# Overflow expert weights gathered in two parts, with the weight table in DRAM split into a gate/up table and a down table

## The chip, the cores and the metric

One Trainium2 chip, all 8 cores, one program on each; no core waits for another. Each core has five instruction streams: TensorE (PE), ScalarE (ACT), VectorE (DVE), GpSimd (POOL) and SyncE (SP). DMAs are issued by SP (hardware queue q1) and by POOL (software queue q0: it alone casts and takes row indices); both queues feed the same 16 DMA engines of the core. The metric is the time in microseconds of the slowest core, as the median of several executions.

## The reference

Two layers over 2 x 8192 tokens of 1024 features (16 meta tokens in front of each sequence). Layer 0 mixes with a short convolution, layer 1 with windowed attention; each is followed by a mixture of experts, which is the part that matters here:

```python
def hierarchical_moe(xn, rg_w, rg_b, re_w, re_b, w_gate, w_up, w_down):
    ...   # top-1 of 4 groups, then top-2 of the 8 experts inside it; combine has 2 nonzeros per row
    for e in range(N_EXPERTS):                      # 32 experts
        hdn = jax.nn.silu(t @ w_gate[e]) * (t @ w_up[e])        # 1024 -> 256
        out = out + (hdn * combine[:, e:e + 1]) @ w_down[e]     # 256 -> 1024
    return out.reshape(shape)
```

## The kernel before, in words

Each core owns 2048 tokens (2176 in layer 0, with the halo) and runs five phases: convolution with routing, experts of layer 0, attention with routing, experts of layer 1, final norm. Routing scatters each token's row into `xs` in DRAM, in two slots (top-2). An expert owns 160 slots; rows beyond them go to overflow slots.

An expert phase (`phase_moe`) is a list of units worked off in a fixed order, `SEQS[l]`: 32 main units "m" (160 tokens of one expert) and 33 (layer 0) or 31 (layer 1) overflow units "o" (128 tokens). The number of overflow units is the worst case; which expert one belongs to is computed on the chip (`overflow_dve`), and a unit that isn't needed has row indices beyond the table, so that its gathers move nothing. The units are computed all the same. The order is m0 m1 o0 o1 m2 o2 m3 o3 ..., alternating but for two places in layer 0 where two overflow units follow each other.

A unit k has these steps, with one queue order per engine written out by hand:

- `XT_pe`: 8 transposes of the token rows (L979), three units ahead.
- `GU_pe`: 32 matmuls with gate and up weights (L1016), one unit ahead of DN. Waits for the weights of its unit, part 0. Counts "gate" and "up".
- `DN_pe`: 4 or 8 matmuls with the down weights (L1040). Waits for the weights, part 1. Counts "down".
- PE's order is GU(k+1), XT(k+3), DN(k).

Weights: main units have three buffers (`arena[:, 0..2]`), overflow units two (`arena[:, 3]` and `wov`), each 6144 columns of bf16: gate and up 0 to 4095, down 4096 to 6143. A main unit's weights come in two parts (`load_w`, L585, from the f32 table `wcat` with a cast, on POOL's queue; or `load_copied`, L591, from the bf16 copy `wb`, on SP's queue, for 15 experts of layer 0 and 18 of layer 1). The copies are made earlier (`copy_w`, L578). An overflow unit's weights come by one indirect gather of 128 rows x 6144 from `wcat` (`load_wo`, helper line L159), issued by POOL.

POOL's order, unit after unit: the token gather of a later overflow unit (`load_xo`, L159, waits for "turn" of the unit whose buffer it takes); then for a main unit `load_w(i + 3, 0)` after "up" and, if the next unit is no overflow unit, part 1 after "down" (else it is kept as `late`); for an overflow unit i `load_wo(i + 2)`, which waits for "down" of unit i, then the `late` part 1, then the scatter of the unit's output to `ys` (L163) after "y67".

Of the kernel before, what the change touches and what calls it, by code (L numbers as in the profile page):

```python
# [23 lines left out]
NE = 32  # L24
# [57 lines left out]
            self.eng.wait_ge(sem, n)  # L82


SOFT = {"x", "win", "wout", "zero", "sc", "sd", "cp", "w", "xo", "wo", "yo", "wk", "wv", "ya", "yb", "cs", "tab", "wq", "woa", "fy"}


COPIED = [[0, 1, 2] + [e for e in range(5, NE, 2) if e not in (13, 23)], [0, 1, 2] + list(range(3, NE, 2))]
PIECE = 128 * 6144 // 3

def build_program():
    nc = bass.Bass("TRN2", target_bir_lowering=False)

    def din(name, shape, dt=F32):
        return nc.dram_tensor(name, list(shape), dt, kind="ExternalInput").ap()
# [16 lines left out]
    kbias_d = din("kbias", [128, 3 * NKB])  # L112
    wr_d = din("wr", [2, D, 36])
    rb_d = din("rb", [2, 128, 36])
    wcat_d = [din("wcat%d" % l, [NE * 128, 6144]) for l in range(2)]
    cst_d = din("cst", [128, NCST])
    triu_d = din("triu", [128, 128])
    outT = nc.dram_tensor("outT", [D, OWN], F32, kind="ExternalOutput").ap()
    xs = nc.dram_tensor("xs", [NSLOT, D], U16).ap()
    ys = nc.dram_tensor("ys", [NSLOT, D], I32).ap()  # L120
    wb_d = [nc.dram_tensor("wb%d" % l, [NE * 128, 6144], BF16).ap() for l in range(2)]

    with ExitStack() as es:
        made, spare, start = {}, [], {}
# [1 line left out]

        def S(name):
            if name not in made:
                fresh = name.rstrip("0123456789") in SOFT or not spare
                if name.startswith(("fy", "wx")):  # L130
                    made[name] = loaded.pop()
                else:
                    made[name] = es.enter_context(nc.semaphore(name)) if fresh else spare.pop()
            return made[name]

        def retire_loads(names, n):
# [135 lines left out]
        def go(l, j):  # L272
            return j + NOV[0] * l
# [296 lines left out]

        def copy_w(l, x):

            i, a = x // 3, PIECE * (x % 3)
            e = COPIED[l][i]
            if x % 3 == 0:
                pool.wait_ge(S("cp%d%d" % (l, i % 4)), 48 * (i // 4))
            dst, src = [w[l][e * 128:(e + 1) * 128, :].rearrange("p f -> (p f)")[a:a + PIECE] for w in (wb_d, wcat_d)]
            nc.gpsimd.dma_start(out=dst, in_=src).then_inc(S("cp%d%d" % (l, i % 4)), 16)  # L578

        PART = [slice(0, 4096), slice(4096, 6144)]  # L580
# [1 line left out]
        def load_w(l, e, part):  # L582

            g, cols = gm(l, e), PART[part]
            nc.gpsimd.dma_start(out=arena[:, g % 3, cols], in_=wcat_d[l][e * 128:(e + 1) * 128, cols]).then_inc(S(("w%d", "wx%d")[part] % (g % 3)), 16)  # L585

        def load_copied(l, e, part):

            g, i, cols = gm(l, e), COPIED[l].index(e), PART[part]
            sp.wait_ge(S("cp%d%d" % (l, i % 4)), 48 * (i // 4 + 1))  # L590
            nc.sync.dma_start(out=arena[:, g % 3, cols], in_=wb_d[l][e * 128:(e + 1) * 128, cols]).then_inc(S(("wc%d", "wd%d")[part] % (g % 3)), 16)  # L591

        def weights_at(l, e, part):

# [22 lines left out]
        def phase_conv():  # L617
            with ExitStack() as st:
# [233 lines left out]
                retire_loads(["x%d" % ti for ti in range(NT0)], 16)  # L852

        def phase_moe(l):
            with ExitStack() as st:
# [22 lines left out]
                def wait_weights(kind, i, part):  # L878
                    if kind == "m":
                        name, n = weights_at(l, i, part)  # L880
                        pe.wait_ge(S(name), n)
                    else:
                        pe.wait_ge(S("wo%d" % (go(l, i) % 2)), 16 * (go(l, i) // 2 + 1))


                def load_x(e):
# [34 lines left out]
                    pool.wait_ge(S("turn"), turn_id[("o", l, j - 5)] + 1 if j >= 5 else 0)  # L921
                    gather(xo[g % 5][:].bitcast(U16), o_rx[l][:, j:j + 1], xs[:], NSLOT - 1).then_inc(S("xo%d" % (g % 5)), 16)

                def load_wo(j):
                    g = go(l, j)
                    pool.wait_ge(S("down"), unit_o[(l, j - 2)] + 1 if j >= 2 else 0)
                    gather(w_of("o", j), o_rw[l][:, j:j + 1], wcat_d[l][:], NE * 128 - 1).then_inc(S("wo%d" % (g % 2)), 16)

                def moe_pool():
                    for name, n in rows_landed(l):  # L930
                        pool.wait_ge(S(name), n)
                    for i in range(5):
                        mm = nc.gpsimd.memset(xo[i][:].bitcast(F32), 0.0)
                    mm.then_inc(S("cleared"), 1)
                    pool.wait_ge(S("cleared"), l + 1)
                    pool.wait_ge(S("table"), 3 * l + 1)
                    for j in range(5):
                        load_xo(j)
                    for j in range(2):
                        pool.wait_ge(S("table"), 3 * l + 2 + go(l, j) % 2)  # L940
                        load_wo(j)
                    late = 0
                    for k in range(K):
                        for kk in (0, 1, 2, 3) if k == 0 else (k + 3,):
                            if kk < K and seq[kk][0] == "o" and seq[kk][1] + 5 < J:
                                load_xo(seq[kk][1] + 5)
                        kind, i = seq[k]
                        if kind == "m":
                            if i + 3 < NE and i + 3 not in COPIED[l]:
                                pool.wait_ge(S("up"), G0 + k + 1)  # L950
                                load_w(l, i + 3, 0)
                                if k + 1 < K and seq[k + 1][0] == "o" and seq[k + 1][1] + 2 < J:
                                    late = i + 3
                                else:
                                    pool.wait_ge(S("down"), G0 + k + 1)
                                    load_w(l, i + 3, 1)
                        else:
                            g = go(l, i)
                            if i + 2 < J:
                                load_wo(i + 2)  # L960
                            if late:
                                load_w(l, late, 1)
                                late = 0
                            pool.wait_ge(S("y67"), G0 + k + 1)
                            scatter(ys[:], o_rx[l][:, i:i + 1], yo[g % 2][:].bitcast(I32), NSLOT - 1).then_inc(S("yo%d" % (g % 2)), 16)
# [799 lines left out]
def prep_shared(inp):  # L1765
# [30 lines left out]
    for l in range(2):  # L1796
        wg = inp["w_gate"][l].reshape(NE, 8, 128, 256).transpose(0, 2, 1, 3).reshape(NE * 128, 2048)
        wu = inp["w_up"][l].reshape(NE, 8, 128, 256).transpose(0, 2, 1, 3).reshape(NE * 128, 2048)
        wd = inp["w_down"][l].reshape(NE, 2, 128, D).transpose(0, 2, 1, 3).reshape(NE * 128, 2048)
        S["wcat%d" % l] = f(np.concatenate([wg, wu, wd], axis=1))  # L1800
    cst = np.zeros((128, NCST), np.float32)

    def put(key, v):
# [62 lines left out]
```

## Time and profile before

| | |
|---|---|
| median of 3 executions | 1780.65 us (1757.41 to 1788.09) |
| profiled execution | 1759.29 us; span of its slowest core 1757.5 us |
| spans of the 8 cores | 1726.7 to 1757.5 us |
| granted TensorE clock | 0.843 to 0.847 on all cores |
| busy, slowest core (core 3) | PE 72%, DVE 48%, ACT 42%, POOL 42% |
| q0 (POOL) | 58800 packets, 178.10 MB, 56.0% of 16 engines |
| q1 (SP) | 50004 packets, 134.33 MB, 22.4% of 16 engines |
| expert phases on core 3 | about 425 to 795 us and 1319 to 1655 us |

MB and GB/s of the profile count what is written: a load with a cast from f32 to bf16 reads twice that.

### The profile page before, as it was taken

What the parts mean: (1) busy time and instruction counts of PE and PEld (TensorE: products, weight loads), DVE (VectorE), ACT (ScalarE), POOL (GpSimd) and SP (SyncE); (2) the same over time, 40 slices, a digit from 0 to 9 for tenths busy, and PEclk for the clock granted to TensorE, in tenths of its full rate; (3) what the DMA queues carried; (4) which work ended last, traced back from release to release, by engine and by line L of the source; (5) the groups of instructions that cost most, each with busy time, mean ns of one, the idle gap of its engine ahead of it and who ended that gap; (6) DMA issues with size and microseconds to landing.
All of it is one profiled execution on the core that took longest, in us unless ns stands there. A gap on an engine that the chain in (4) does not pass through costs nothing.

```text
span 1757.5 us, 34125 instructions; the slowest of 8 cores (1726.7 to 1757.5 us)
## 1 busy us (share of the span) xinstructions
PE 1257.3 (72%) x11490; PEld 964.0 (55%) x11490; DVE 848.1 (48%) x1947; ACT 746.4 (42%) x1197; POOL 738.6 (42%) x920
## 2 busy tenths in 40 slices
PE   2898899963576976872568786778726877888553
PEld 2787788853464765651335564554524655666442
DVE  2567576655222222221357778777652322322277
ACT  2454354431232432332367766666412333333253
POOL 2011423234232433314687667664242333333387
PEclk8999899976798998985778888888857999999855
DMA  9998987982799898979877544445446899999695
GB/s 167 241 149 189 163 125 125 174 144 84 165 244 228 212 255 191 223 202 200 168 137 142 112 121 99 88 85 98 106 181 146 222 248 248 248 265 254 207 316 189
DMA packets 108973, 314.60 MB, mean 179 GB/s; under 512 B 36803, under 2 KB 47427, under 8 KB 98388
## 3 DMA queue, kind: packets, MB, share of 16 engines
q0 software_dynamic: 58800, 178.10, 56.0%
q1 hardware_dynamic: 50004, 134.33, 22.4%
q8 instruction: 96, 1.57, 0.4%
q14 instruction: 73, 0.60, 0.1%
HBM read 566.13 MB, written 163.58 MB: 415 GB/s over the span
## 4 chain that ended last, share of the span: by engine, by line
PE 38%; DMA 23%; DVE 15%; issue 11%; POOL 8%; ACT 4%; DVEq 1%; POOLq 0%; ACTq 0%; SPq 0%
DMA sb_arena<-wcat,sb_o_rw 11%; PE psb L1016 9%; PE psb L682 7%; DMA sb_wov<-wcat,sb_o_rw 6%; PE psb L1040 5%; PE psb L386 4%; PE psb L1360 3%; DMA ys<-sb_yh 3%; PE psb L694 2%; PE psb L979 2%; DMA sb_arena<-w_in 2%; POOL sb_xq L1273 2%; POOL sb_y L159 1%; PE psb L1411 1%; PE psb L298 1%
## 5 line engine op out<-in xcount | busy, mean ns | idle before, releaser
L1125 DVE TENSOR_TENSOR sb_hd<-psb,sb_sil 128x256 bf16<-128x256 f32 (+1 forms) x128 | 58.6, 458 | 481.0 <-PE psb L1016 448.4
L682 PE MATMUL psb<-sb_xnA,sb_arena 128*128 128x256 bf16 (+1 forms) x1728 | 204.3, 281 | 22.5 <-DVE sb_xnA L781 12.1
L682 PEld LDWEIGHTS psb<-sb_xnA,sb_arena 128*128 128x128 bf16 x1728 | 170.1, 104 | 46.6 <-issue 23.8
L1040 PE MATMUL psb<-sb_arena,sb_hd 128*128 128x512 bf16 (+1 forms) x640 | 166.5, 391 | 0.6 <-ACT sb_yo L1087 0.3
L1016 PEld LDWEIGHTS psb<-sb_xT,sb_arena 128*128 128x128 bf16 x2048 | 144.0, 99 | 25.9 <-issue 25.2
L1016 PE MATMUL psb<-sb_xT,sb_arena 128*128 128x160 bf16 x2048 | 156.1, 236 | 0.7 <-ACT sb_sil L1073 0.7
L1083 ACT ACTIVATE sb_yh<-psb 32x1024 f32<-32x1024 f32 x64 | 64.8, 1013 | 184.2 <-PE psb L1040 171.7
L159 POOL DMA_INDIRECT sb_xo<-xs,sb_o_rx x64 | 65.8, 1028 | 183.3 <-PE psb L979 140.9
L1016 PE MATMUL psb<-sb_xU,sb_arena 128*128 128x128 bf16 x1024 | 71.7, 235 | 76.6 <-DMA sb_arena<-wcat,sb_o_rw 76.6
L1073 ACT ACTIVATE sb_sil<-psb 128x256 f32<-128x256 f32 (+1 forms) x128 | 52.6, 411 | 168.3 <-PE psb L1016 163.5
L1016 PE MATMUL psb<-sb_xU,sb_wov 128*128 128x128 bf16 x1024 | 73.3, 238 | 70.5 <-DMA sb_wov<-wcat,sb_o_rw 70.2
L1064 ACT ACTIVATE sb_xT<-psb 128x1024 bf16<-128x1024 bf16 x64 | 65.5, 1024 | 123.7 <-PE psb L979 121.0
L1016 PEld LDWEIGHTS psb<-sb_xU,sb_arena 128*128 128x128 bf16 x1024 | 66.8, 107 | 90.4 <-issue 89.4
L1016 PEld LDWEIGHTS psb<-sb_xU,sb_wov 128*128 128x128 bf16 x1024 | 68.5, 108 | 83.9 <-issue 82.4
L163 POOL DMA_INDIRECT xs<-sb_xr,sb_slot x66 | 71.0, 1076 | 86.1 <-DVE sb_slot L484 41.4
L578 POOL DMA_DIRECT2D wb<-wcat x99 | 53.3, 545 | 98.3 <-PE psb L682 98.0
L1040 PEld LDWEIGHTS psb<-sb_arena,sb_hd 128*128 128x128 bf16 (+1 forms) x640 | 54.8, 100 | 71.0 <-issue 35.2
L159 POOL DMA_INDIRECT sb_y<-ys,sb_slot x66 | 71.8, 1088 | 40.3 <-PE psb L1421 20.9
L159 POOL DMA_INDIRECT sb_wov<-wcat,sb_o_rw x32 | 32.3, 1010 | 132.9 <-PE psb L1040 112.1
L1360 PE MATMUL psb<-sb_xq,sb_arena 128*128 128x256 bf16 x512 | 70.0, 297 | 23.6 <-POOL sb_xq L1273 12.5
L163 POOL DMA_INDIRECT ys<-sb_yo,sb_o_rx x64 | 64.4, 1007 | 53.4 <-ACT sb_yo L1087 37.9
L1134 DVE COPY sb_ym<-psb 128x1024 f32<-128x1024 f32 x64 | 78.1, 1221 | 17.0 <-PE psb L1040 16.5
(209 smaller groups left out, 2877.6 us busy)
## 6 DMA issues: line engine op xcount, KB each, us to landing
wb<-wcat POOLq DMA_DIRECT2D x99, 512.0 KB, 11.2
sb_arena<-wb SPq DMA_DIRECT2D x33, 1024.0 KB
ys<-sb_ym SPq DMA_DIRECT2D x64, 512.0 KB
sb_arena<-wcat POOLq DMA_DIRECT2D x31, 1024.0 KB
sb_arena<-wb SPq DMA_DIRECT2D x33, 512.0 KB
sb_xg<-xs SPq DMA_DIRECT2D x64, 256.0 KB
sb_arena<-wcat POOLq DMA_DIRECT2D x31, 512.0 KB
xs<-sb_zrow SPq DMA_DIRECT2D x1, 10240.0 KB, 119.0
```

The lines of the kernel that those rows point to most:

```text
L159: return nc.gpsimd.indirect_dma_start(out=out, out_offset=None, in_=src, in_offset=bass.IndirectOffsetOnAxis(ap=idx, axis=0), bounds_check ...
L163: return nc.gpsimd.indirect_dma_start(out=dst, out_offset=bass.IndirectOffsetOnAxis(ap=idx, axis=0), in_=src, in_offset=None, bounds_check ...
L386: mm = nc.tensor.matmul(ps[:, 3584 + 64 * b:3584 + 64 * b + 36], lhsT=B["x32"][:, c, 128 * b:128 * b + 128], rhs=B["wr"][:, c, :], start=( ...
L578: nc.gpsimd.dma_start(out=dst, in_=src).then_inc(S("cp%d%d" % (l, i % 4)), 16)
L682: mm = nc.tensor.matmul(ph(bank, half, n), lhsT=wcol(j, c, part), rhs=xn[ti % 2][:, c, :n], start=(c == 0), stop=(c == NCH - 1))
L1016: mm = nc.tensor.matmul(ps[:, bank * 512 + f * n:bank * 512 + (f + 1) * n], lhsT=w_[:, col:col + 128], rhs=x_[:, c, 0:n], start=(c == 0), ...
L1040: mm = nc.tensor.matmul(ps[0:b - a, (bank + half) * 512:(bank + half + 1) * 512], lhsT=hd[G % 2][:, f, a:b], rhs=w_[:, col:col + 512], sta ...
L1064: nc.scalar.activation(out=xT[gm(l, i) % 5][:, :, 0:128], in_=ps[:, (n % 2) * 512:(n % 2) * 512 + 512].bitcast(BF16).rearrange("p (c x) -> ...
L1083: nc.scalar.activation(out=yh[g % 2][:], in_=ps[0:T2, 3072:4096], func=AF.Copy).then_inc(S("y67"), 1)
L1125: nc.vector.tensor_tensor(out=hd[G % 2][:, :, 0:n], in0=ps[:, 1536:1536 + 2 * n].rearrange("p (f x) -> p f x", f=2), in1=sil[G % 2][:, :, ...
L1134: nc.vector.tensor_copy(out=ym[g % 2][:], in_=ps[:, 2048:3072]).then_inc(S("ymc"), 1)
L1360: mm = nc.tensor.matmul(ph(4, half, n), lhsT=w3[:, c, col + half * 128:col + half * 128 + 128], rhs=x_[:, c, :n], start=(c == 0), stop=(c ...
```

## The change

The table `wcat` (6144 columns) becomes two tables, `wgu` (4096) and `wdn` (2048), and so do the bf16 copies. `load_wo` gets a part: part 0 gathers 128 rows x 4096 after "up" of unit j - 2, part 1 gathers 128 rows x 2048 after "down" of unit j - 2; each has its own semaphore (`wo`, `wp`), and `GU_pe` and `DN_pe` wait for their own. POOL issues them one behind the other at the place of the old one. Copies keep their count and size (three pieces of 262144 elements each), main loads too. Semaphores of loads are drawn from a pool of retired ones in a slightly different way. The core of the diff:

```diff
-PIECE = 128 * 6144 // 3
+PIECE = 64 * 4096
...
-    wcat_d = [din("wcat%d" % l, [NE * 128, 6144]) for l in range(2)]
+    wgu_d = [din("wgu%d" % l, [NE * 128, 4096]) for l in range(2)]
+    wdn_d = [din("wdn%d" % l, [NE * 128, 2048]) for l in range(2)]
...
-            nc.gpsimd.dma_start(out=arena[:, g % 3, cols], in_=wcat_d[l][e * 128:(e + 1) * 128, cols]).then_inc(S(("w%d", "wx%d")[part] % (g % 3)), 16)
+            nc.gpsimd.dma_start(out=arena[:, g % 3, cols], in_=(wgu_d, wdn_d)[part][l][e * 128:(e + 1) * 128, :]).then_inc(S(("w%d", "wx%d")[part] % (g % 3)), 16)
...
-                        pe.wait_ge(S("wo%d" % (go(l, i) % 2)), 16 * (go(l, i) // 2 + 1))
+                        pe.wait_ge(S(("wo%d", "wp%d")[part] % (go(l, i) % 2)), 16 * (go(l, i) // 2 + 1))
...
-                def load_wo(j):
+                def load_wo(j, part):
                     g = go(l, j)
-                    pool.wait_ge(S("down"), unit_o[(l, j - 2)] + 1 if j >= 2 else 0)
-                    gather(w_of("o", j), o_rw[l][:, j:j + 1], wcat_d[l][:], NE * 128 - 1).then_inc(S("wo%d" % (g % 2)), 16)
+                    pool.wait_ge(S(("up", "down")[part]), unit_o[(l, j - 2)] + 1 if j >= 2 else 0)
+                    gather(w_of("o", j)[:, PART[part]], o_rw[l][:, j:j + 1], (wgu_d, wdn_d)[part][l][:], NE * 128 - 1).then_inc(S(("wo%d", "wp%d")[part] % (g % 2)), 16)
...
                             if i + 2 < J:
-                                load_wo(i + 2)
+                                load_wo(i + 2, 0)
+                                load_wo(i + 2, 1)
```

## Rows read from the trace of the kernel before

**Rows 1.** The page's slices: DMA busy share, 40 equal slices of the span.

```profile
DMA  9998987982799898979877544445446899999695
```

**Rows 2.** The chain of waits, its shares by line.

```profile
DMA sb_arena<-wcat,sb_o_rw 11%; PE psb L1016 9%; PE psb L682 7%; DMA sb_wov<-wcat,sb_o_rw 6%; PE psb L1040 5%; PE psb L386 4%; PE psb L1360 3%; DMA ys<-sb_yh 3%; PE psb L694 2%; PE psb L979 2%; DMA sb_arena<-w_in 2%; POOL sb_xq L1273 2%; POOL sb_y L159 1%; PE psb L1411 1%; PE psb L298 1%
```

**Rows 3.** Waits, whole span: who for whom, us in total, times, longest.

```profile
POOL sb_wov L159 <- PE psb L1040: 112.1, 24, 11.0
...
POOL sb_arena L159 <- PE psb L1040: 95.5, 23, 9.8
...
PE psb L1016 <- DMA sb_arena<-wcat,sb_o_rw: 76.6, 23, 18.8
...
PE psb L1016 <- DMA sb_wov<-wcat,sb_o_rw: 70.2, 22, 15.4
```

**Rows 4.** Windows: PE, PEld, DVE, ACT, POOL busy, clock, DMA share, GB/s.

```profile
600.00:680.00 80.00, 59.21 (x664) 44.14 (x663) 22.15 (x38) 27.54 (x36) 28.35 (x32) 0.94 1.02 241
816.00:828.00 12.00, 4.96 (x33) 3.98 (x34) 2.67 (x3) 5.33 (x12) 5.47 (x4) 0.50 1.01 177
1345.00:1380.00 35.00, 31.09 (x330) 24.11 (x328) 9.43 (x17) 12.70 (x17) 10.36 (x11) 0.87 0.68 161
1380.00:1600.00 220.00, 176.39 (x2017) 131.91 (x2015) 62.07 (x107) 80.87 (x108) 79.42 (x87) 0.97 1.02 250
```

**Rows 5.** DMA queues, 1380 to 1600 us: packets, MB, share of 16 engines.

```profile
q0 software_dynamic: 10919, 16.99, 52.1%
q1 hardware_dynamic: 11013, 37.78, 49.0%
```

**Rows 6.** Lines, 1380 to 1600 us: busy, mean ns, idle before, releaser.

```profile
L1016 PE MATMUL psb<-sb_xU,sb_arena 128*128 128x128 bf16 x352 | 23.3, 229 | 26.7 <-DMA sb_arena<-wcat,sb_o_rw 26.7
L1016 PE MATMUL psb<-sb_xU,sb_wov 128*128 128x128 bf16 x351 | 22.6, 225 | 16.9 <-DMA sb_wov<-wcat,sb_o_rw 16.7 <-issue 0.2
```

**Rows 7.** Timeline, layer 1: start, us, instruction, idle before and its releaser.

```profile
1380.70 1.03 POOL L159 DMA_INDIRECT sb_arena<-wcat,sb_o_rw  x1 [3.84 <-PE psb L1040]
...
1383.88 1.02 POOL L159 DMA_INDIRECT sb_xo<-xs,sb_o_rx  x1 [0.27 <-issue]
...
1388.16 1.95 PE L1016 MATMUL psb<-sb_xU,sb_arena 128*128 128x128 bf16 x32 [0.54 <-DMA sb_arena<-wcat,sb_o_rw]
1388.39 1.01 POOL L159 DMA_INDIRECT sb_wov<-wcat,sb_o_rw  x1 [3.49 <-PE psb L1040]
...
1394.98 1.03 PE L1040 MATMUL psb<-sb_arena,sb_hd 128*128 128x512 bf16 x4
...
1398.90 3.19 PE L1016 MATMUL psb<-sb_xU,sb_wov 128*128 128x128 bf16 x32 [2.89 <-DMA sb_wov<-wcat,sb_o_rw]
```

**Rows 8.** DMA queues, 1391 to 1398 us.

```profile
q1 hardware_dynamic: 566, 2.31, 94.7%
q0 software_dynamic: 567, 0.04, 8.4%
```

**Rows 9.** Timeline, layer 0: a gather behind direct loads, and a later one.

```profile
438.13 1.75 POOL L585 DMA_DIRECT2D sb_arena<-wcat  x3
...
443.47 1.01 POOL L159 DMA_INDIRECT sb_arena<-wcat,sb_o_rw  x1 [0.27 <-ACT sb_yo L1087]
...
464.64 3.57 PE L1016 MATMUL psb<-sb_xU,sb_arena 128*128 128x128 bf16 x32 [18.81 <-DMA sb_arena<-wcat,sb_o_rw]
...
685.85 3.57 PE L1016 MATMUL psb<-sb_xU,sb_wov 128*128 128x128 bf16 x32 [12.75 <-DMA sb_wov<-wcat,sb_o_rw]
```

**Rows 10.** Timeline, layer 1's first gather; then q0 of core 3 and core 5.

```profile
1328.96 0.99 POOL L159 DMA_INDIRECT sb_wov<-wcat,sb_o_rw  x1 [7.44 <-DVE sb_wov L1140]
...
1344.46 3.57 PE L1016 MATMUL psb<-sb_xU,sb_wov 128*128 128x128 bf16 x32 [15.35 <-DMA sb_wov<-wcat,sb_o_rw]
...
q0 software_dynamic: 58800, 178.10, 56.0%
...
q0 software_dynamic: 58800, 176.47, 56.9%
```

More of the change, by code:

```diff
@@ L82, in wait_ge @@
             self.eng.wait_ge(sem, n)
-SOFT = {"x", "win", "wout", "zero", "sc", "sd", "cp", "w", "xo", "wo", "yo", "wk", "wv", "ya", "yb", "cs", "tab", "wq", "woa", "fy"}
+SOFT = {"x", "win", "wout", "zero", "sc", "sd", "cp", "w", "xo", "wo", "yo", "wk", "wv", "ya", "yb", "cs", "tab", "wq", "woa", "fy", "wx", "wp"}
 COPIED = [[0, 1, 2] + [e for e in range(5, NE, 2) if e not in (13, 23)], [0, 1, 2] + list(range(3, NE, 2))]
-PIECE = 128 * 6144 // 3
+PIECE = 64 * 4096
 def build_program():
@@ L120, in build_program @@
     ys = nc.dram_tensor("ys", [NSLOT, D], I32).ap()
-    wb_d = [nc.dram_tensor("wb%d" % l, [NE * 128, 6144], BF16).ap() for l in range(2)]
+    bgu_d = [nc.dram_tensor("bgu%d" % l, [NE * 128, 4096], BF16).ap() for l in range(2)]
+    bdn_d = [nc.dram_tensor("bdn%d" % l, [NE * 128, 2048], BF16).ap() for l in range(2)]
     with ExitStack() as es:
@@ L128, in S @@
             if name not in made:
[L129 to L133, printed above, removed]
+                pool_of = loaded if name.rstrip("0123456789") in SOFT else spare
+                made[name] = pool_of.pop() if pool_of else es.enter_context(nc.semaphore(name))
             return made[name]
@@ L571, in copy_w @@
         def copy_w(l, x):
-            i, a = x // 3, PIECE * (x % 3)
+            i, part = x // 3, x % 3
             e = COPIED[l][i]
-            if x % 3 == 0:
+            if part == 0:
                 pool.wait_ge(S("cp%d%d" % (l, i % 4)), 48 * (i // 4))
-            dst, src = [w[l][e * 128:(e + 1) * 128, :].rearrange("p f -> (p f)")[a:a + PIECE] for w in (wb_d, wcat_d)]
+            a = 0 if part == 2 else PIECE * part
+            dst, src = [w[l][e * 128:(e + 1) * 128, :].rearrange("p f -> (p f)")[a:a + PIECE] for w in ((bdn_d, wdn_d) if part == 2 else (bgu_d, wgu_d))]
             nc.gpsimd.dma_start(out=dst, in_=src).then_inc(S("cp%d%d" % (l, i % 4)), 16)
@@ L590, in load_copied @@
             sp.wait_ge(S("cp%d%d" % (l, i % 4)), 48 * (i // 4 + 1))
-            nc.sync.dma_start(out=arena[:, g % 3, cols], in_=wb_d[l][e * 128:(e + 1) * 128, cols]).then_inc(S(("wc%d", "wd%d")[part] % (g % 3)), 16)
+            nc.sync.dma_start(out=arena[:, g % 3, cols], in_=(bgu_d, bdn_d)[part][l][e * 128:(e + 1) * 128, :]).then_inc(S(("wc%d", "wd%d")[part] % (g % 3)), 16)
         def weights_at(l, e, part):
@@ L851, in phase_conv @@
                 retire(("ssA", "lnA", "rsA"), NT0)
-                retire_loads(["x%d" % ti for ti in range(NT0)], 16)
+                retire_loads(["x%d" % ti for ti in range(NT0)] + ["win%d" % j for j in range(8)], 16)
         def phase_moe(l):
@@ L940, in moe_pool @@
                         pool.wait_ge(S("table"), 3 * l + 2 + go(l, j) % 2)
-                        load_wo(j)
+                        load_wo(j, 0)
+                        load_wo(j, 1)
                     late = 0
@@ L1799, in prep_shared @@
         wd = inp["w_down"][l].reshape(NE, 2, 128, D).transpose(0, 2, 1, 3).reshape(NE * 128, 2048)
-        S["wcat%d" % l] = f(np.concatenate([wg, wu, wd], axis=1))
+        S["wgu%d" % l] = f(np.concatenate([wg, wu], axis=1))
+        S["wdn%d" % l] = f(wd)
     cst = np.zeros((128, NCST), np.float32)
```

## The prediction, made before the changed kernel ran

> **What bounds the kernel now.** I read the views in this order. The page's slices [rows 1] show where the DMA engines are full: slices 10 to 17 and 31 to 36 of the two expert phases stand at 7 to 9 tenths, the attention between them at 4 or 5. The chain of waits [rows 2] puts 11% and 6% of the span on the overflow weight gathers, 17% or some 300 us, which is what the change aims at. The waits [rows 3] cut that down: PE stood still for these gathers 76.6 + 70.2 = 146.8 us in 45 waits, and POOL stood ready with them 112.1 + 95.5 = 207.6 us in 47 waits, 4.4 us each, until "down" came. On this view alone one would give the change up to 147 us.
>
> The question is why a gather takes so long to land, when nearly all of them move nothing: q0 of core 3 wrote 178.10 MB and q0 of core 5 176.47 [rows 10], and 1.63 MB is one gather of 128 x 6144 bf16 (1.57 MB). Core 3 has one real overflow gather in the whole run, in layer 1; the other 63 are empty.
>
> The timeline [rows 7] shows it in the regular stretch. POOL issues the wov gather at 1388.39, after 3.49 us of waiting for "down". PE starts the matmuls that need it at 1398.90, after a wait of 2.89 us: 10.5 us from issue to use. In between the queues [rows 8] show q0 serving 567 packets with 0.04 MB in 7 us while q1 serves 566 packets with 2.31 MB. q0 is working off its queue of tiny packets (128 rows per empty gather or scatter, 8 per engine) one for one with q1's big ones. So the gather isn't slow, it stands in line: behind the arena gather of 1380.70, a part 1 load, a scatter, the token gather of 1383.88. A q0 packet costs the engine little (8.4% of 7 us x 16 engines / 567 = 17 ns), a q1 packet 94.7% x 7 x 16 / 566 = 187 ns.
>
> And both queues together are full. From 1380 to 1600 the DMA share is 1.02 and the rate 250 GB/s written [rows 4]; with the cast read at twice its size it is (2 x 16.99 + 37.78) MB / 220 us = 326 GB/s [rows 5]. A stretch with only cast loads of one queue makes 177 x 2 = 354 GB/s (816 to 828 us) [rows 4]. PE is busy 176.4 of these 220 us, and its 43.4 us of waits for gathers [rows 6] are what is left over when 22 overflow and 21 or 22 main units take the time of their bytes, 10 us a pair. I take DMA throughput as the bound here and in the like stretches of layer 0 (600 to 680: share 1.02, 241 GB/s [rows 4]); with two more such stretches there, estimated at 120 us from the slices [rows 1], about 420 us in all are bound by bytes. By contrast 1345 to 1380 has a DMA share of 0.68 and PE busy 31.1 of 35 us: PE sets the pace there.
>
> The Trainium skill, HBM Reference, "Specifications (TRN2)", gives each core of a pair about 358 GB/s when both stream. The trace's 326 comes near it and never above over a long stretch; by the skill's figure the stretch of 220 us could shrink to 200 us at most, by mine to 203.
>
> **The change part by part.** The sum is made against the profiled execution, 1759.29 us (span 1757.5). That one is near the lowest of three runs; the median lies 21 us above, so I add the difference to the median.
>
> *Gate/up gather earlier: 0 us in the full stretches.* POOL passes "up" of the old unit long before "down", because the token gather ahead of it waits for a transpose that PE makes after those matmuls. The new gather leaves at once, for the pair above about 1385 instead of 1388.4 [rows 7]. But POOL issued nothing in the gap, so nothing in q0 is overtaken: the gather stands behind the same packets, and it lands when they are served. A gain needs a q0 that has run dry before 1388; the 567 tiny packets served from 1391 on [rows 8] are over four times 128 rows, four DMAs standing in line, and say that it hadn't. Bounds: 0 to the whole 3.5 to 4.4 us of earlier issue per unit; I take 0, since the row of the very unit shows the line.
>
> *Long stalls: no gate gain, a small loss.* The worst waits are of another kind. In layer 0 the gather issued at 443.47 waits behind three direct loads of 438.13 and lands for 464.64, a stall of 18.81 us [rows 9]. POOL wasn't waiting for "down" there (idle 0.27), so the new one leaves at the same time. The stall that ends at 685.85 (12.75 us) is alike, and with one more of 10 us between them I count three of this kind. Each now has one more empty gather ahead: 8 packets per engine, each with a q1 packet between, 8 x (187 + 17) ns = 1.6 us at most, 0 if q1 is empty by then. Three times 0.8 = +2.4 us, bounds 0 to +4.9.
>
> *One real gather: a gain.* In layer 1 the gather issued at 1328.96 is alone in q0 but for the next; PE waits for it 15.35 us until 1344.46 [rows 10]. Gate and up are two thirds of it. Its bytes move in about 12 us, the last third in 4.1 us: PE starts 4.1 us earlier, and the down part, landing when the whole did, is hidden behind the steps between GU and DN of a unit (6.8 us from 1388.16 to 1394.98 [rows 7]). After it comes the PE-paced stretch, so the gain carries into the full stretch and every load there is issued earlier: -4.1 us, bounds 0 (the full stretch starts with its own backlog) to -5.1 (a third of 15.35). Core 5, without one, gains nothing.
>
> *Down gather: 64 more empty gathers.* On POOL each costs 1.0 us. It stands at the old one's place; in 47 of the cases POOL waited there anyway, in the other 17 the part 1 load and the scatter behind it leave 1.3 us later, and no row of the waits shows PE waiting for main weights at all: nothing. POOL is busy 79 of 220 us [rows 4]. On the engines each adds 8 packets x 17 ns = 0.14 us; in 420 us of full stretches at one overflow unit per 10 us that is 42 x 0.14 = +6 us at most, +3 if a tiny packet overlaps its neighbour; I take +4. Its own landing: one gather's packets after the old landing, at most 1.6 us, against the 6.8 us before DN needs it: hidden.
>
> *Two tables: 0.* The bytes, the rows of 16 and 8 KB and the copies of 1 MB are as before. Only the pitch of the rows changes. The cast load of 816 to 828 comes from a table whose rows are read whole, and makes 354 GB/s, more than the full stretches [rows 4]. Semaphores and start-up: 0.
>
> Sum: 0 + 2.4 - 4.1 + 4 + 0 = +2.3 us, 1761.6 for the profiled execution, 1783 for the median.
>
> **The rivals.**
>
> *It is latency after all (faster).* If the full share only counts packets that wait, PE could go on with gathers landing 4.4 us earlier, until the engines really are full at 354 GB/s: 420 us x (1 - 326/354) = 33 us less, 1748. For it: PE waits in every second unit, 45 waits, and none for main weights. Against it: q0 never dry, shares that add up to 1.02.
>
> *The line in q0 gets longer (slower).* If what counts is how fast q0 gets through its packets, each added gather costs its turns in full: 8 x 204 ns = 1.6 us for every overflow unit in the full stretches, 42 x 1.6 = +67 us, 1848; half of it, +34 us and 1815, if q1 has a packet ready half of the time. It decides from the point at which q1's packets taken in these turns are ones that nobody needs yet, so that q1 runs dry later while q0 still has its loads. For it: 567 packets against 566 [rows 8]. Against it: q1's work has to be done anyway in a stretch that is bound by bytes, and an empty q1 gives q0 the whole engine.
>
> The Trainium skill, DMA: Bandwidth & Descriptors, "Queues, rings and completion order", says that an engine takes turns between its queues packet by packet. The trace agrees, with 567 against 566 packets. The skill's packets hold many descriptors, and by that a gather of 8 rows an engine might be one turn only, so that the added line would be 0.2 us instead of 1.6.
>
> *It doesn't do what it says:* gate and up issued early in name only, since POOL reaches the place late. That holds for the long stalls, and it is in the sum.
>
> **How the numbers follow.** Bound by bytes, nothing gained or lost beyond a few us: 0.75. Latency: 0.10. Longer line: 0.15. A measurement of this kernel can tell about 2% from no change, 36 us: below 1745 or above 1816. The likeliest case spans 1750 to 1800 (terms from -5 to +11 us, and runs of one kernel 30 us apart). Below 1748 and above 1818 I leave out less than 0.2. Faster by over 2%: 0.08, within: 0.78, slower: 0.14.
>
> **What the profile after would show.** Right: from 1380 to 1600 (or where that stretch then lies) DMA share 1.0, some 250 GB/s and 10 us a pair as before; POOL's waits for "down" as before, now ahead of the down gather, with the gate gather some 3 to 4 us earlier; PE's waits for gate gathers little changed; the first wait of layer 1 near 11 us; the 18.8 us stall in layer 0 still there. Wrong: PE's waits for gathers halved and GB/s above 265 (latency); or a pair above 11 us with GB/s below 240 (longer line). PE waiting in DN for the down gather would mean that I mis-sized its 6.8 us of cover.

## The result, and the profile after

The changed kernel took 1800.13 us (median of 5 executions, 1787.20 to 1824.91), the one before 1759.24 us on the same chip (median of 5, 1757.41 to 1788.09). The ratio is 1.0157 with a 95% interval of 1.0105 to 1.0209: slower by about 28 us (0.0157 x 1759.24 = 27.6). The interval excludes "no change", and it reaches past 2%, so that a loss of more than 2% isn't excluded either. Ratios here compare fast executions with fast ones: in some executions, two of the changed kernel's five among them, the cores of one die ran at a lower granted clock and took longer. The profiled execution took 1787.20 us, its slowest core 1786.0 us against 1757.5. The forecast had +2.3 us for what turned out as +28.

The spans of all cores come first. Before, they were 1754.5, 1740.2, 1736.9, 1757.5, 1744.0, 1726.7, 1744.3 and 1753.7 us for cores 0 to 7, 1744.7 in the mean; after, they are 1755.0, 1750.1, 1766.8, 1751.4, 1774.2, 1763.1, 1777.0 and 1786.0, 1765.5 in the mean. So the mean core lost 20.7 us and the slowest 28.5, and it is another core: core 3, on which the prediction was worked out, is 6 us faster in this execution, core 7 is 32 us slower.

The page of core 7, as [rows 1] and the queue rows of [rows 10]: the slices and the two queues.

```profile
DMA  9998998955899898979875554446528999999595
...
q0 software_dynamic: 68016, 179.73, 56.9%
q1 hardware_dynamic: 50004, 134.33, 22.3%
```

q0 has 9216 packets more than before, 64 x 144: one added gather of 128 rows of the down table shows as 144 packets. q1 is unchanged.

The phases, from the barriers between them in the timeline, as means over the cores: the experts of layer 0 went from 374.9 to 381.4 us and those of layer 1 from 336.9 to 349.5; attention went from 520.9 to 521.5. The loss sits where the overflow weights are gathered.

The waits of core 7 and, below, of core 3 (who for whom; us in total, times, longest), against [rows 3]:

```profile
PE psb L1018 <- DMA sb_arena<-wgu,sb_o_rw: 84.5, 21, 18.3
POOL sb_wov L158 <- PE psb L1042: 78.8, 25, 6.0
...
PE psb L1018 <- DMA sb_wov<-wgu,sb_o_rw: 71.5, 18, 10.2
POOL sb_arena L158 <- PE psb L1042: 67.0, 25, 5.3
```

```profile
POOL sb_wov L158 <- PE psb L1042: 80.1, 25, 5.7
PE psb L1018 <- DMA sb_arena<-wgu,sb_o_rw: 77.2, 18, 21.0
POOL sb_arena L158 <- PE psb L1042: 69.7, 24, 5.5
PE psb L1018 <- DMA sb_wov<-wgu,sb_o_rw: 65.6, 21, 10.8
```

On core 3 PE's waits for gate and up come to 142.8 us where they were 146.8. But core 3 had the longest of these waits before; on core 7 they went from 137.8 to 156.0 us, and in the mean of the 8 cores from 129.5 to 146.2. That is 16.7 of the 20.7 us that the mean core lost; the matmuls themselves got 4.2 us longer (PE busy 1264.5, then 1268.6 us, at a granted clock of 0.846, then 0.839). Nobody waits in DN for the down part on any core. POOL still waits for "down", now ahead of the down gather only, 149.8 us on core 3 where it was 207.6.

The windows 1380 to 1600, of core 7 and of core 3 (PE, PEld, DVE, ACT, POOL busy, clock, DMA share, GB/s), against [rows 4]:

```profile
1380.00:1600.00 220.00, 172.64 (x1846) 131.28 (x1845) 58.17 (x99) 74.16 (x99) 92.19 (x100) 0.91 0.96 232
```

```profile
1380.00:1600.00 220.00, 174.96 (x1957) 132.72 (x1955) 59.70 (x102) 78.87 (x105) 96.28 (x104) 0.93 0.99 246
```

Core 7 had a share of 1.01 and 249 GB/s there before. Over the 8 cores the share went from 1.01 to 0.97 and the rate from 250 to 240 GB/s. The distance between two overflow units on PE in that stretch went from 10.29 us to 10.67 (8 cores; 11.15 on core 7, 10.61 on core 3). The engines aren't busier with the added packets: their share falls by 4 points. The queues of that stretch on core 7, before (first line) and after:

```profile
q0 software_dynamic: 10885, 16.42, 50.2%
...
q0 software_dynamic: 12752, 15.77, 49.6%
q1 hardware_dynamic: 10172, 34.97, 46.2%
```

q0 worked off 1867 more packets than before in no more engine time.

The timeline of core 7 shows how they come to stand still, against [rows 7]:

```profile
1385.74 1.00 POOL L158 DMA_INDIRECT sb_wov<-wgu,sb_o_rw  x1 [0.27 <-issue]
...
1388.97 0.99 POOL L158 DMA_INDIRECT sb_wov<-wdn,sb_o_rw  x1 [2.23 <-PE psb L1042]
...
1398.88 1.03 POOL L158 DMA_INDIRECT sb_arena<-wgu,sb_o_rw  x1 [0.27 <-issue]
...
1403.33 1.95 PE L1018 MATMUL psb<-sb_xU,sb_wov 128*128 128x128 bf16 x32 [1.65 <-DMA sb_wov<-wgu,sb_o_rw]
...
1412.39 0.99 POOL L158 DMA_INDIRECT sb_wov<-wdn,sb_o_rw  x1 [3.56 <-PE psb L1042]
1413.65 1.00 POOL L162 DMA_INDIRECT ys<-sb_yo,sb_o_rx  x1 [0.27 <-issue]
...
1418.31 3.57 PE L1018 MATMUL psb<-sb_xU,sb_arena 128*128 128x128 bf16 x32 [6.68 <-DMA sb_arena<-wgu,sb_o_rw]
...
1423.50 1.02 POOL L158 DMA_INDIRECT sb_xo<-xs,sb_o_rx  x1 [8.85 <-PE psb L981]
```

The gate gather leaves 3.2 us ahead of the down gather (1385.74 against 1388.97), as meant, but from its issue to its use pass 17.6 us, where [rows 7] had 10.5. Over the waits above 0.5 us of this stretch the median from issue to use was 11.0 us before and is 15.1 now (means of 8 cores): 4.1 us longer, and the lead over the down gather is 3.6 us in the median of all pairs of the stretch. After the scatter of 1413.65 POOL issues nothing for nearly 10 us. It stands at the token gather, which waits 8.85 us for PE's transposes (L981), and these come behind the matmuls that started late, at 1418.31. The next main load and the next gate gather stand behind that token gather, so what was queued runs out. The slices and the queues of core 7 from 1420 to 1425:

```profile
DMA  9899999899234646786374536257312111011010
...
q1 hardware_dynamic: 234, 0.52, 33.4%
q0 software_dynamic: 576, 0.13, 24.3%
```

From about 1423.6 on the engines are all but idle: q0 has no load left (its 576 packets hold 0.13 MB), and q1 has next to none. That this is new is seen in the DMA slices of 1380 to 1600 (5.5 us each) of core 7, first before the change, then after:

```profile
DMA  9999999999999999999999999999999999999999
```

```profile
DMA  9999999879999999499999999999999649999999
```

The two kinds of long stall on core 3, against [rows 9] and [rows 10]:

```profile
439.40 1.01 POOL L158 DMA_INDIRECT sb_arena<-wgu,sb_o_rw  x1 [0.27 <-ACT sb_yo L1089]
...
462.68 3.57 PE L1018 MATMUL psb<-sb_xU,sb_arena 128*128 128x128 bf16 x32 [20.99 <-DMA sb_arena<-wgu,sb_o_rw]
...
1326.80 0.99 POOL L158 DMA_INDIRECT sb_wov<-wgu,sb_o_rw  x1 [6.79 <-DVE sb_wov L1142]
...
1336.73 3.57 PE L1018 MATMUL psb<-sb_xU,sb_wov 128*128 128x128 bf16 x32 [9.78 <-DMA sb_wov<-wgu,sb_o_rw]
```

The stall of layer 0 grew from 18.81 to 20.99 us; that of the real gather in layer 1 fell from 15.35 to 9.78. Over the 8 cores the first long stall of layer 0 grew from 15.2 to 18.9 us in the mean, on core 7 from 12.07 to 18.26.

### The profile page after: what moved, and what is told of

The parts are those of the page before. It is cut to its first block, busy times and chain, and to the rows that moved or that the text cites. A ratio compares the mean times of both kernels' runs of the same rounds, so it can differ in the third digit from the quotient of the medians.

```text
span 1786.0 us, 34313 instructions; the slowest of 8 cores (1750.1 to 1786.0 us)
## 1 busy us (share of the span) xinstructions
PE 1277.6 (72%) x11490; PEld 984.1 (55%) x11490; DVE 850.3 (48%) x1947; ACT 746.4 (42%) x1197; POOL 801.8 (45%) x984
## 3 DMA queue, kind: packets, MB, share of 16 engines
q0 software_dynamic: 68016, 179.73, 56.9%
## 4 chain that ended last, share of the span: by engine, by line
PE 36%; DMA 25%; DVE 14%; issue 11%; POOL 9%; ACT 4%; DVEq 1%; another core or an unknown queue 0%; POOLq 0%; ACTq 0%; SPq 0%
DMA sb_arena<-wgu,sb_o_rw 15%; PE psb L1018 8%; PE psb L682 7%; DMA sb_wov<-wgu,sb_o_rw 6%; PE psb L385 4%; PE psb L1362 4%; PE psb L1042 3%; PE psb L694 2%; PE psb L981 2%; PE psb L1413 2%; POOL sb_y L158 2%; DMA sb_arena<-w_in 2%; POOL sb_xq L1275 2%; DMA sb_y<-ys,sb_slot 1%; PE psb L297 1%
## 5 line engine op out<-in xcount | busy, mean ns | idle before, releaser
L682 PE MATMUL psb<-sb_xnA,sb_arena 128*128 128x256 bf16 (+1 forms) x1728 | 204.4, 281 | 20.6 <-DVE sb_xnA L781 12.1
L1018 PEld LDWEIGHTS psb<-sb_xT,sb_arena 128*128 128x128 bf16 x2048 | 143.9, 99 | 27.5 <-issue 26.5
L1018 PE MATMUL psb<-sb_xT,sb_arena 128*128 128x160 bf16 x2048 | 156.0, 235 | 2.5 <-ACT sb_sil L1075 2.5
L1018 PE MATMUL psb<-sb_xU,sb_arena 128*128 128x128 bf16 x1024 | 78.7, 248 | 84.5 <-DMA sb_arena<-wgu,sb_o_rw 84.5
L1018 PE MATMUL psb<-sb_xU,sb_wov 128*128 128x128 bf16 x1024 | 79.1, 248 | 75.6 <-DMA sb_wov<-wgu,sb_o_rw 71.5
L1018 PEld LDWEIGHTS psb<-sb_xU,sb_arena 128*128 128x128 bf16 x1024 | 73.9, 113 | 97.3 <-issue 95.2
L1018 PEld LDWEIGHTS psb<-sb_xU,sb_wov 128*128 128x128 bf16 x1024 | 74.0, 113 | 88.5 <-issue 86.1
L1136 DVE COPY sb_ym<-psb 128x1024 f32<-128x1024 f32 x64 | 78.1, 1220 | 16.0 <-PE psb L1042 14.8
L808 DVE TENSOR_TENSOR sb_u<-psb,sb_gcs 128x256 f32<-128x256 f32 (+1 forms) x72 | 29.3, 408 | 114.3 <-PE psb L682 88.4
L1362 PEld LDWEIGHTS psb<-sb_xq,sb_arena 128*128 128x128 bf16 x512 | 53.9, 108 | 45.9 <-issue 33.6
```

Of the source, the lines that this page charges most:

```text
L682: mm = nc.tensor.matmul(ph(bank, half, n), lhsT=wcol(j, c, part), rhs=xn[ti % 2][:, c, :n], start=(c == 0), stop=(c == NCH - 1))
L1018: mm = nc.tensor.matmul(ps[:, bank * 512 + f * n:bank * 512 + (f + 1) * n], lhsT=w_[:, col:col + 128], rhs=x_[:, c, 0:n], start=(c == 0), ...
L1136: nc.vector.tensor_copy(out=ym[g % 2][:], in_=ps[:, 2048:3072]).then_inc(S("ymc"), 1)
L1362: mm = nc.tensor.matmul(ph(4, half, n), lhsT=w3[:, c, col + half * 128:col + half * 128 + 128], rhs=x_[:, c, :n], start=(c == 0), stop=(c ...
```

## The experiments

Two theories stood at the start. The **line** theory: the added empty down gathers cost the time, by the turns they take or by what they delay. The **rest** theory: something else in the edit does, the tables, the order of POOL's waits, or POOL's own time. Later the question became what an empty gather costs with, and what bounds the stretch. Each ratio below is to the kernel before, with its 95% interval, and times in us are that ratio's distance from 1 times the 1759 to 1773 us of the kernel before in the same measurement; the diffs of runs 2 to 4 are against the changed kernel, the others against the one before.

### 1. One empty gather more, and nothing else

```diff
+                        gather(junk[n % 2][:], o_rx[l][:, i:i + 1], triu_d[:], 127).then_inc(S("ex%d" % (n % 2)), 16)
...
+                            load_none(i)
```

The call stands behind `load_wo(i + 2)`, which is left whole.

> The kernel before, with one more empty gather (128 row indices beyond its table, nothing moved) after each overflow weight gather, 64 in all; tables, parts and waits as before. Longer line (each added gather costs turns in POOL's DMA queue): slower, ratio about 1.015 like the change, q0's packets 58800 + 9216. Two tables (the DRAM layout costs): no change, 0.997 to 1.003. Early issue (the order of waits on POOL costs): no change.

Measured: 1.0098 (1.0059 to 1.0137), some 17 us. q0 of its page has 60848 packets, 2048 more and not 9216: a gather of 128 rows of 512 B shows as 32 packets. So 64 gathers that move nothing, in few packets, already cost over half of the change's loss, 17 / 64 = 0.27 us each. Forecast for the line theory were 9216 packets and 1.015.

### 2. The two tables alone

```diff
-                    gather(w_of("o", j)[:, PART[part]], o_rw[l][:, j:j + 1], (wgu_d, wdn_d)[part][l][:], NE * 128 - 1)
+                    gather(w_of("o", j), o_rw[l][:, j:j + 1], wcat_d[l][:], NE * 128 - 1)
```

The main loads and the copies read the two tables, the overflow gathers a whole one.

> The changed kernel's two tables for main loads and copies, but the overflow gather in one piece from the old table, after the down matmuls, as before. Longer line: no change against the kernel before, 0.997 to 1.003. Two tables: slower, about 1.015. Early issue: no change.

Measured: 0.9999 (0.9970 to 1.0028). The tables cost nothing.

### 3. Both parts late

```diff
-                    pool.wait_ge(S(("up", "down")[part]), unit_o[(l, j - 2)] + 1 if j >= 2 else 0)
+                    pool.wait_ge(S("down"), unit_o[(l, j - 2)] + 1 if j >= 2 else 0)
```

> The changed kernel with both gather parts issued only after the down matmuls. Longer line: as slow as the change, 1.012 to 1.020, and a little slower if the early issue gains anything at all. Early issue as the cause of the loss: back to 1.000 to 1.005. Two tables: 1.015 as the change.

Measured: 1.0186 (1.0101 to 1.0271). The early issue isn't what costs; it isn't shown to bring anything either, since the interval holds the change's 1.0157.

### 4. The gate gather ahead of the direct load

```diff
+                            if k + 1 < K and seq[k + 1][0] == "o" and seq[k + 1][1] + 2 < J:
+                                load_wo(seq[k + 1][1] + 2, 0)
```

These lines stand ahead of `load_w(i + 3, 0)`.

> The changed kernel with the gate gather put ahead of the main unit's direct load on POOL, so that it overtakes 1 MB in the queue instead of only leaving earlier. Longer line: the place in the line is what counts, so that this gains over the change, ratio 0.99 to 1.005, and PE's waits for gate gathers fall clearly below 156 us. Bound by bytes in full stretches: no more than 10 us gained over the change. Two tables: 1.015 as the change.

Measured: 1.0062 (1.0036 to 1.0088). With as many gathers and packets as the change (68016 in q0), a place one load further forward in the line gives back 1% of the 1.6%, about 17 us, where a bound by bytes alone had allowed 10. PE's waits for the gate gathers are 120.7 us in the mean of the cores, where the change had 146.1 (and 6.7 for the down parts, where it had none). Over half of the 17 us can lie in one place: the first long stall of layer 0, where the gather had stood behind direct loads, is 9.3 us in the mean of the cores, where the change had 18.9. So what the added gathers cost isn't engine time that is simply spent; it hangs on who stands behind whom.

### 5. An empty gather of 4 KB rows

```diff
+                        gather(junk[n % 2][:], o_rx[l][:, i:i + 1], w_out_d[:], D - 1).then_inc(S("ex%d" % (n % 2)), 16)
```

> As the first experiment, but the added empty gather has rows of 4 KB, as the change's down part has: q0's packets should rise by 64 x 144 = 9216, as in the change, where the first one's narrow rows gave only 64 x 32 = 2048. If the cost goes by packets in the line: clearly above the first one's 1.0098, about 1.016 to 1.03. If it goes by gathers (a fixed price for each, on POOL or in the queue): 1.010 again.

Measured: 1.0155 (1.0094 to 1.0216), 27 us. The page's queues and the window 1380 to 1600 of its core 4:

```profile
q0 software_dynamic: 68016, 180.88, 57.2%
```

```profile
1380.00:1600.00 220.00, 176.55 (x1901) 136.06 (x1922) 59.48 (x102) 75.52 (x101) 93.38 (x100) 0.90 0.94 229
```

The same packets as the change, the same loss, and the same fall of the DMA share, with the weight gather whole and issued when it always was. With run 2 this settles the cause of the loss: the added empty gathers account for it, within the intervals, at 0.43 us each (27.5 / 64). From issue to use the whole gather now takes 12.1 us in the median, where it was 11.0 (8 cores, as above): it lands about a microsecond later for the empty one of the unit before. That this gather costs more than the one of run 1 isn't shown, as the two intervals overlap.

### 6. POOL's time alone

```diff
+                            nc.gpsimd.memset(junk[:], 0.0).then_inc(S("pb"), 1)
```

One microsecond on POOL, and no DMA.

> The kernel before with a memset of about 1 us on POOL at the place of the added gather, and no added DMA. If POOL's own time costs (main loads and scatters issued 1 us later): 1.005 to 1.010. If only the DMA queue matters: 0.998 to 1.003.

Measured: 0.9987 (0.9955 to 1.0019). A microsecond more of POOL's own time per overflow unit costs nothing.

### 7. The direct load behind the gather

```diff
-                                load_w(l, i + 3, 0)
...
+                                load_w(l, late, 0)
```

The first line stood after "up" of the main unit, the second stands after `load_wo(i + 2)` of the overflow unit behind it.

> The kernel before with the direct main load of part 0 issued behind the overflow gather instead of ahead of it (some 4 us later); no added DMA. If the place in the line is what a gather waits for: PE's waits for gathers well below 147 us and a ratio of 0.985 to 0.998. If the stretches are bound by bytes: 0.995 to 1.003. If the later main load then is late itself: above 1.003, with waits for main weights in the trace.

Measured: 1.0152 (1.0128 to 1.0177). Not a DMA more than before, only another order. The waits of its core 4:

```profile
PE psb L1017 <- DMA sb_wov<-wcat,sb_o_rw: 76.8, 22, 8.6
PE psb L1017 <- DMA sb_arena<-wcat,sb_o_rw: 49.2, 13, 9.3
ACT sb_yo L1088 <- DMA ys<-sb_yo,sb_o_rx: 42.2, 22, 6.5
PE psb L1017 <- DMA sb_arena<-wcat: 26.7, 13, 4.1
```

The waits for gathers stayed on this core (126.0 us, and 125.0 before) and are 122.7 us in the mean of the cores, where they were 129.5. In their place PE waits for main weights, 26.7 us here and 19 to 30 us on the other cores, which it did on no core before. Before, such a load left 4.4 us ahead of the gather (on core 4 at 1442.60, the gather at 1447.05); now it leaves 1 us behind it. The main loads had no such 5 to 6 us to spare.

### 8. No overflow gathers after the first two of each layer

```diff
-                        pe.wait_ge(S("wo%d" % (go(l, i) % 2)), 16 * (go(l, i) // 2 + 1))
+                        pe.wait_ge(S("wo%d" % (go(l, i) % 2)), 16 * (l + 1))
...
-                                load_wo(i + 2)
+                                pool.wait_ge(S("down"), unit_o[(l, i)] + 1)
```

> The kernel before without the overflow weight gathers after the first two of each layer (left out: later overflow units compute with old weights). PE then never waits for them. If the full stretches are bound by bytes: a gain of 10 to 40 us only, 0.977 to 0.994, and PE waits for main weights instead. If it is the gathers' latency that bounds: up to 147 us less, 0.92 to 0.95.

Measured: 0.9881 (0.9853 to 0.9910), 21 us less. The waits of its core 4 and its window 1380 to 1600:

```profile
POOL ys L163 <- ACT sb_yo L1087: 282.3, 49, 19.9
...
ACT sb_yh L1083 <- DMA ys<-sb_yh: 150.9, 17, 14.5
```

```profile
1380.00:1600.00 220.00, 172.66 (x1933) 133.60 (x1950) 61.01 (x103) 74.21 (x102) 52.39 (x60) 0.91 0.99 242
```

With 60 of 64 gathers gone and PE's waits for them down from 125.0 us to 11 on this core (129.5 to 9 in the mean), the kernel gains 21. The waits went over to ACT, which stands before a buffer whose output hasn't been written, and PE waits for ACT, 119 us in the mean of the cores. The forecast had them go to the main weights, for which PE waits 3 us. Whether the outputs come late for their bytes or for their place in the fixed order of issue wasn't separated. The experts of layer 0 took 365 us (from 375), those of layer 1 335 (from 337, over 7 cores). In layer 1, with a DMA share of 0.99, next to nothing is gained.

### 9. An empty gather of 16 rows

```diff
+                        gather(junk[n % 2][0:16, :], o_rx[l][0:16, i:i + 1], triu_d[:], 127).then_inc(S("ex%d" % (n % 2)), 16)
```

> As the first experiment, but the added empty gather has 16 row indices, one per engine, instead of 128; q0's packets should again rise by about 64 x 32 = 2048. If an added gather costs by its packets: 1.0098 again. If it costs by its rows (descriptors built and fetched, whatever packets they are put in): near 1.001 to 1.004. If any DMA in POOL's queue has a fixed price: 1.008 to 1.010.

Inconclusive in size: its four executions lie between 1774 and 1815 us and gave no interval; the median is 1800.75 against 1769.89. Its page shows 60848 packets in q0, as many as with 128 rows. It shows no sign that fewer rows are cheaper.

### 10. A small DMA on SP's queue

```diff
+                        nc.sync.dma_start(out=junk[n % 2][:], in_=triu_d[:]).then_inc(S("ex%d" % (n % 2)), 16)
```

> The kernel before with one small load (128 rows of 512 bytes) on SP's queue q1 per overflow unit, 64 in all, nobody waiting for it. If small DMAs cost engine time wherever they stand: about 1.01. If they cost by lengthening the line in q0 that the gathers stand in: 0.998 to 1.003.

Measured: 1.0147 (1.0110 to 1.0183), 26 us. Its bytes, 4.19 MB at 326 GB/s, make 13 of them at most, by an estimate that lets all of them fall into full stretches. The rest, 13 us or more, some 0.2 us each, goes by no bytes: an added small DMA costs in q1 too, where 128 rows of 512 B show as 144 packets. So the forecast of the line in q0 alone (no cost, up to 1.003) missed. The waits of its core 3 name other victims:

```profile
ACT sb_yh L1092 <- DMA ys<-sb_yh: 92.6, 12, 14.2
PE psb L1025 <- DMA sb_arena<-wcat,sb_o_rw: 62.3, 17, 16.7
PE psb L1025 <- DMA sb_wov<-wcat,sb_o_rw: 51.4, 13, 16.0
```

### 11. Three overflow weight buffers

```diff
-                    return arena[:, 3, :] if go(l, i) % 2 == 0 else wov[:, :]
+                    return (arena[:, 3, :], wov[:, :], wov2[:, :])[go(l, i) % 3]
...
-                    pool.wait_ge(S("down"), unit_o[(l, j - 2)] + 1 if j >= 2 else 0)
+                    pool.wait_ge(S("down"), unit_o[(l, j - 3)] + 1 if j >= 3 else 0)
...
-                xo = [sb(st, "xo%d" % i, [128, D], BF16) for i in range(5)]
+                xo = [sb(st, "xo%d" % i, [128, D], BF16) for i in range(3)]
```

> The kernel before with three overflow weight buffers instead of two (and three token buffers instead of five, for room): the gather stays whole, is issued a pair of units earlier, and no DMA is added. If the gather's place in the line is what PE waits for, and not bytes: PE's waits for gathers gone and the ratio near that without gathers, 0.985 to 0.992. If bytes bound the full stretches: most of the waits go over to the output writes and main weights, 0.992 to 1.000.

Measured: 0.9971 (0.9939 to 1.0002). The waits of its core 0 and its window:

```profile
ACT sb_yo L1085 <- DMA ys<-sb_yo,sb_o_rx: 160.1, 29, 14.9
ACT sb_yh L1081 <- DMA ys<-sb_yh: 30.2, 11, 4.2
PE psb L1038 <- DMA sb_arena<-wcat: 26.4, 16, 3.0
PE psb L1014 <- DMA sb_arena<-wcat,sb_o_rw: 21.4, 4, 9.9
```

```profile
1380.00:1600.00 220.00, 180.03 (x1994) 136.48 (x1993) 61.42 (x105) 78.37 (x107) 76.82 (x84) 0.93 1.01 242
```

This is the change's aim reached by another way, at no extra DMA: a gather issued a whole pair earlier. PE's waits for gathers fall from 137.0 to 33 us (21.4 above and 11.6 for `wov`), and the ratio puts the gain at 5 us, with no change inside its interval. The waits moved: in the mean of the cores PE now waits 30 us for gathers (129.5 before), 42 for main weights (none before) and 48 for ACT, which stands before an overflow output that hasn't been written. The three token buffers are no rival here, as PE never waits for a token gather. It is the fastest version here that leaves nothing out, and isn't shown to beat the kernel before.

### 12. Two empty gathers of 2 KB rows

```diff
+                    for r in range(2):
+                        n = 2 * go(l, i) + r
+                        gather(junk[n % 4][:].bitcast(U16), o_rx[l][:, i:i + 1], xs[:], D - 1).then_inc(S("ex%d" % (n % 4)), 16)
```

> The kernel before, plus two empty gathers of 2 KB rows per overflow unit behind the weight gather, into buffers that nobody reads. A token gather of that row size shows as 80 packets, so this adds 128 gathers and 128 x 80 = 10240 packets, nearly as many packets as the change or the gather of 4 KB rows added (9216) but in twice as many DMAs. If the price of an empty gather goes by its packets, it costs about 27.5 x 10240 / 9216 = 31 us, a ratio near 1.017. If it is a fixed price per DMA plus one per packet, as the two earlier runs with one gather of 32 and of 144 packets give it (17.3 and 27.4 us for 64 gathers: 0.22 us per DMA and 1.4 ns per packet), it costs 128 x 0.22 + 10240 x 0.0014 = 43 us, 1.024. If it is wholly the number of DMAs, at 0.27 to 0.43 us each, 35 to 55 us, 1.020 to 1.031. If the engines have room for all that comes after the first, it stays near 1.015.

Measured: 1.0184 (1.0115 to 1.0252), 32 us for 10240 packets in 128 gathers. It lies on the price by packets (1.017), yet its interval reaches the 1.024 of a fixed price and one per packet, and run 1 speaks against packets alone: two ninths of run 5's packets cost over half of its time. The three and the change together:

| added per overflow unit | packets in all | ratio | us | us per gather |
|---|---|---|---|---|
| 1 gather, 512 B rows | 2048 | 1.0098 (1.0059 to 1.0137) | 17 | 0.27 |
| 1 gather, 4 KB rows | 9216 | 1.0155 (1.0094 to 1.0216) | 27 | 0.43 |
| 2 gathers, 2 KB rows | 10240 | 1.0184 (1.0115 to 1.0252) | 32 | 0.25 |
| the change: 1 gather, 8 KB rows | 9216 | 1.0157 (1.0105 to 1.0209) | 28 | 0.43 |

The DMA share of 1380 to 1600, a mean of 8 cores, goes with these times, if roughly: 1.01 or 1.02 before and in runs 2, 6 and 11; 0.95 in runs 3, 5 and 12, 0.97 in the change, 0.98 in runs 1 and 7, 0.99 in runs 4 and 9. (Run 10, with bytes of its own, has 1.00, and run 8, which waits for its outputs, 0.99.) Part of this is the fixed window, since layer 1 starts later in a slower run. Taken from 61 us after the first expert matmul of layer 1 to 57 us before the last, the share is 1.02 before, 0.97 in the change and 0.96 in runs 3, 5 and 12, but 1.00 or 1.01 in runs 1, 4, 7 and 9. So in the change and in runs 3, 5 and 12, with 9216 or 10240 packets more, the engines stood still for some of the time; for the 27 us of run 7 and the 17 of run 1 that is hardly shown.

## Why the prediction was right or wrong

**The bound: right, and closer to a second one than said.** Taking away PE's waits (runs 8 and 11) gave 21 us and 5 us of some 130 in the mean of the cores, with the waits gone over to other DMAs. That fits stretches bound by what the queues can move, with the waits on PE as what is left over. What the prediction missed is that a loop lies right beside it: a gather lands late, GU and the transposes behind it start late, POOL's token gather waits for these transposes, and the next main load and gate gather stand behind the token gather. Before, the queues of the full stretch hardly ran dry: of the 40 DMA slices of 1380 to 1600 all stood at 9 on seven cores, and all but one on the eighth. After, every core has at least one slice below 9. That the longer line closes this loop is read from the timeline (8.85 us until 1423.50 on core 7); no run takes the loop apart. More delay in it cost 28 us here, where less of it (run 11) gained 5.

**Gate/up earlier, 0 us: right in its result, and its reason held.** The lead was 3.2 us in the pair shown and 3.6 in the median, as forecast ("3 to 4"), and the landing took 4.1 us longer: it stood behind the same packets and more. Run 3, with the lead given up, isn't different from the change.

**Long stalls, +2.4 us: about right for core 3, too small for the others.** The three stalls of core 3 were 18.81, 10.18 and 12.75 us and are 20.99, 11.29 and 10.80, 1.3 us more in sum; the first grew by 2.2 us, past the 1.6 at most of the prediction. Over the cores the first one alone grew by 3.7 us, on core 7 by 6.2. The cause that the prediction gave, one more empty gather ahead, isn't borne out: with added empty gathers and the weight gather whole the mean stays at 15.0, 14.8 and 15.2 us (runs 1, 5 and 12), and it grows only where the gather is split (18.9 in the change, 18.2 in run 3). Why is open.

**One real gather, -4.1 us: right, slightly small.** PE's wait on core 3 fell by 5.6 us (15.35 to 9.78), past the bound of 5.1, and core 3 as a whole was 6 us faster in the profiled execution. But the metric is the slowest core, and that became core 7, whose first wait of layer 1 went from 12.67 to 10.19 only. A term that holds for one core ought to have been summed for each.

**Down gather, +4 us: the step that failed.** The term is "64 more empty gathers", mis-sized: 27 us measured by itself (run 5), 28 in the change. The prediction priced a gather by the time of its packets on the engines, 8 x 17 ns = 0.14 us at most and about 0.1 taken (the runs show 9 packets an engine); it costs 0.43 us over all 64, or 0.65 us if all falls on the 42 of the full stretches (27.5 / 42). The recorded durations of empty packets don't hold the price, as the share shows: the engines didn't get busier, they got idle. POOL's microsecond is free, as said (run 6), and its own landing was hidden, as said (no wait in DN).

"No row shows PE waiting for main weights: nothing" was a cover that wasn't measured. It is thin: run 7 puts one load a few microseconds later and loses 27 us. The down gather stands ahead of the part 1 load and the scatter too, but by 1.3 us only, and in the change PE still waits for main weights on no core: here the cover held.

**Two tables, 0: right** (run 2).

**The rivals.** The latency rival is out (run 11 gives it what it wants, and the kernel stays within 0.6%). The longer line is the nearest to what the runs show: the gathers land later for the empty ones (run 5), and a place further forward gives time back (run 4). But its condition, that q1 runs dry while q0 still has its loads, isn't what the trace shows: from 1420 to 1425 both run dry, as POOL has issued no load since 1403.43. And a price of the line in q0 alone doesn't explain run 10. At its full price, 67 us, it was too dear; 28 us is near the half price of 34 that goes with q1 having a packet ready half of the time, though that half itself wasn't measured. Its signs, a pair above 11 us and less than 240 GB/s, came true on cores 6 and 7 (11.15 and 232 on core 7) and not on core 3 (10.61, 246). The sign "PE's waits for gate gathers little changed" held on core 3 and failed in the mean of the cores (129.5 to 146.2 us).

The Trainium skill, DMA: Bandwidth & Descriptors, "Queues, rings and completion order", lets a packet hold up to 64 descriptors, and the prediction drew from it that an added gather might be one turn an engine. For rows of 512 B that is near what run 1 shows: 32 packets, two an engine. For rows of 4 and 8 KB the runs show 144, nine an engine. The Trainium skill, DMA: Bandwidth & Descriptors, "Anatomy of one DMA — SWDGE (gpsimd) path", gives each DMA a fixed cost of about 2 us, whatever it moves. The runs agree that a DMA has a price when it moves nothing, but beside other work only 0.27 us per gather reaches the end in run 1; that this is a part of that fixed cost isn't shown.

**What stays open.** Whether an empty gather delays the line by a fixed time of its own or by its turns wasn't separated: runs 1, 5 and 12 leave both in, run 9 gave no interval. Nor is it shown how the price in q1 (run 10) comes about, why the first stall of layer 0 grew, or why the loss was so uneven between the cores.

## What to carry to other kernels

Where the DMA share stands at 1 and a buffer is reloaded only after its last use, price an added small DMA by a run with an empty one in its place, not by the recorded time of its packets; here it was three times dearer (0.43 us against 0.14). A wait of PE for a load in such a stretch is no gain to be had: look for what the waits will move to. And splitting a transfer to issue a part of it earlier brought nothing here, as the part joined the same line, and cost what the additional DMA costs; a third buffer issues it earlier without one, though its 0.3% isn't shown to be a gain.

## What the hardware showed that wasn't expected

- An indirect gather whose 128 row indices all lie beyond the table shows as 32 packets with rows of 512 B, 80 with 2 KB, and 144 with 4 KB or more; with 16 indices of 512 B rows it is 32 packets still (runs 1, 12, 5, 9). On each of 16 engines these are 2, 5, 9 and 2 packets, which fits one for each 4 KB of its rows and one more.
- A microsecond of POOL's time per overflow unit costs nothing (run 6), an empty gather of about that length 0.25 to 0.43 us as a DMA (runs 12, 1, 5), and a 64 KB load on the hardware queue, which shows as 144 packets, some 0.2 us beyond its bytes (run 10).
- Moving one load behind one gather in the same queue, with the same DMAs, cost 1.5% (run 7), and moving a gather ahead of a load gave back 1% (run 4, against the change).
